# Input layer norm of a hybrid attention and convolution layer: the transposes of 128-token blocks by DMA in place of PE and ACT

### Which function is being tuned?

```python
# x: (16, 2048, 1024) float32
def _layer_norm(x, g, b):
    mu = jnp.mean(x, axis=-1, keepdims=True)
    var = jnp.mean(jnp.square(x - mu), axis=-1, keepdims=True)
    return (x - mu) * lax.rsqrt(var + LN_EPS) * g + b

def _hybrid_layer(x, w_in, ...):
    h = x @ w_in                                  # (.., 9 * 1024)
    q, k, v, z_sb, c_val, c_gate, z_cv, g_sb, g_cv = jnp.split(h, SPLIT_POINTS, axis=-1)
    o_sb = _stick_breaking_attention(q, k, v)     # 16 heads of 64, causal
    y_sb = (o_sb * silu(z_sb)) @ w_sb_proj
    u = conv31(c_val * sigmoid(c_gate))           # causal, depthwise
    u = silu(_layer_norm(u, conv_ln_g, conv_ln_b))
    y_cv = (u * silu(z_cv)) @ w_cv_proj
    merged = sigmoid(g_sb) * y_sb + sigmoid(g_cv) * y_cv
    return _layer_norm(ALPHA * x + merged @ w_out, ln_g, ln_b)

def reference(x, ...):
    h = _layer_norm(x, ln_in_g, ln_in_b)          # the input layer norm
    return _hybrid_layer(h, ...)                  # DEPTH = 1
```

### What was edited?

SyncE issues one DMA transpose per block, from `hbs` straight into `hT`, in the loop that loads the blocks: the transpose of block k-4 follows the load of block k. PE's transposes and ScalarE's copies are gone. GpSimd waits for the transpose of the block three earlier before it writes a buffer of `hbs` again, and SyncE waits for all transposes before the barrier.

```diff
@@ sp_prog
-                for tb in range(NB):
-                    g = s * NB + tb
-                    if g >= NXT:
-                        e.wait_ge(s_t1, g - NXT + 1)
-                        e.wait_ge(s_mv, g - NXT + 1)
-                    e.dma_start(out=xts[g % NXT], in_=x_d[s, tb * 128:(tb + 1) * 128, :]).then_inc(s_x[g % NXT], 16)
+                for k in range(NB + 4):
+                    if k < NB:
+                        g = s * NB + k
+                        if g >= NXT:
+                            e.wait_ge(s_t1, g - NXT + 1)
+                            e.wait_ge(s_mv, g - NXT + 1)
+                        e.dma_start(out=xts[g % NXT], in_=x_d[s, k * 128:(k + 1) * 128, :]).then_inc(s_x[g % NXT], 16)
+                    if k >= 4:
+                        tb = k - 4
+                        g = s * NB + tb
+                        e.wait_ge(s_hb, g + 1)
+                        e.dma_start(out=hT3[:, :, tb * 128:(tb + 1) * 128], in_=hbs[g % NHB],
+                                    transpose=True).then_inc(s_ltr[g % NHB], 16)
+                for j in range(NHB):
+                    e.wait_ge(s_ltr[j], 16 * (((s + 1) * NB - 1 - j) // NHB + 1))
@@ pool_prog
                     if g >= NHB:
-                        e.wait_ge(s_ltr, g - NHB + 1)
+                        e.wait_ge(s_ltr[g % NHB], 16 * (g // NHB))
@@ pe_prog
-                for tb in range(NB):
-                    g = s * NB + tb
-                    b = tb % 2
-                    e.wait_ge(s_hb, g + 1)
-                    if g >= 2:
-                        e.wait_ge(s_ht, g - 1)
-                    for fc in range(NCH):
-                        ins = e.matmul(out=lg[b][:, fc * 128:(fc + 1) * 128], lhsT=hbs[g % NHB][:, fc * 128:(fc + 1) * 128],
-                                       rhs=identb[:, :], start=True, stop=True)
-                    ins.then_inc(s_ltr, 1)
@@ act_prog
-                    if 0 <= k - 8 < NB:
-                        g = s * NB + k - 8
-                        tb = k - 8
-                        e.wait_ge(s_ltr, g + 1)
-                        e.activation(out=hT3[:, :, tb * 128:(tb + 1) * 128],
-                                     in_=lg[(k - 8) % 2][:, :].rearrange("p (c t) -> p c t", c=NCH), func=AF.Copy).then_inc(s_ht, 1)
```

More of the change, by code:

```diff
@@ L245, in build_program @@
         s_hb = sem("s_hb")
-        s_ltr = sem("s_ltr")
-        s_ht = sem("s_ht")
+        s_ltr = [sem("s_ltr%d" % i) for i in range(NHB)]
         s_w = [sem("s_w%d" % i) for i in range(NWS)]
```

### What did one profiled run look like?

One profiled execution on the slowest core, in us unless ns is written; L12 is line 12 of the kernel. 1 busy time (PEld: TensorE's weight loads), 2 busy tenths in 40 slices (PEclk: granted clock), 3 DMA queues, 4 the chain that ended last, 5 costly groups with the idle time before them and its releaser, 6 DMA issues.

```text
span 3236.3 us, 48203 instructions; the slowest of 8 cores (3209.6 to 3236.3 us)
## 1 busy us (share of the span) xinstructions
PE 2529.9 (78%) x15076; PEld 1284.3 (40%) x15272; DVE 2261.8 (70%) x1979; ACT 1134.0 (35%) x1613; POOL 1814.8 (56%) x1069
## 2 busy tenths in 40 slices
PE   4588888888988995794517888889889889958843
PEld 3554444444433442341207444444445334423421
DVE  4439999999931786524972599999999128764178
ACT  2324444444411233312342344444444113342132
POOL 1427777777731477442552477777777115773436
PEclk9988998888679997897857888888885899979976
DMA  3337777775543423435242577666766433244252
GB/s 93 53 40 114 114 116 118 114 112 105 105 63 34 75 59 72 88 36 137 77 163 28 74 112 116 111 107 109 118 107 110 49 35 74 59 89 71 32 154 98
DMA packets 797976, 286.43 MB, mean 89 GB/s; under 512 B 759300, under 2 KB 779780, under 8 KB 797734
## 3 DMA queue, kind: packets, MB, share of 16 engines
q1 hardware_dynamic: 610534, 233.00, 34.0%
q0 software_dynamic: 187200, 50.34, 16.0%
HBM read 157.43 MB, written 33.55 MB: 59 GB/s over the span
## 4 chain that ended last, share of the span: by engine, by line
PE 50%; DVE 15%; DMA 12%; issue 11%; POOL 5%; ACT 4%; SPq 2%; POOLq 1%; DVEq 0%; ACTq 0%
PE lg L514 16%; PE po L514 13%; DVE U L937 7%; PE po L617 4%; PE lg L602 4%; POOL U L445 4%; DMA v_phases<-U 3%; ACT U L755 3%; PE lg L557 3%; DMA U<-w_out 2%; DMA U<-U 2%; PE lg L658 2%; PE po L658 2%; PE lg L597 2%; PE lg L599 1%
## 5 line engine op out<-in xcount | busy, mean ns | idle before, releaser
L937 DVE TENSOR_TENSOR_SCAN U<-U,po 128x1536 f32<-128x1536 f32 (+15 forms) x512 | 1221.7, 2408 | 47.1 <-ACT U L755 47.0
L445 POOL TENSOR_TENSOR U<-U 128x1536 bf16<-128x1536 f32 (+15 forms) x512 | 1022.4, 2000 | 364.7 <-DVE U L937 331.6
L755 ACT ACTIVATE U<-lg 128x1024 f32<-128x1024 f32 (+7 forms) x768 | 568.4, 775 | 553.3 <-PE lg L602 384.7
L514 PE MATMUL lg<-hT,ws 128*128 128x512 bf16 x2148 | 523.5, 398 | 139.4 <-ACT sg L805 59.5
L514 PE MATMUL po<-hT,ws 128*128 128x512 bf16 x1798 | 507.4, 428 | 71.5 <-DVE U L909 53.1
L617 PE MATMUL po<-U,R 128*64 128x128 bf16 x4352 | 390.0, 242 | 29.3 <-DMA U<-U 29.1
L514 PEld LDWEIGHTS lg<-hT,ws 128*128 128x128 bf16 x2176 | 219.1, 102 | 425.5 <-issue 194.9
L617 PEld LDWEIGHTS po<-U,R 128*64 128x64 bf16 x4352 | 298.6, 122 | 198.0 <-issue 190.4
L602 PE MATMUL lg<-U 64*128 64x384 bf16 (+3 forms) x1248 | 350.7, 386 | 0.6
L514 PEld LDWEIGHTS po<-hT,ws 128*128 128x128 bf16 x1920 | 190.8, 106 | 306.9 <-issue 146.4
L331 POOL DMA_DIRECT2D ws<-w_in x144 | 129.2, 902 | 290.9 <-PE lg L514 117.8
(11 more groups left out here) (124 smaller groups left out, 2922.1 us busy)
## 6 DMA issues: line engine op xcount, KB each, us to landing
ws<-w_in POOLq DMA_DIRECT2D x144, 256.0 KB, 5.9
U<-x SPq DMA_DIRECT2D x64, 512.0 KB, 4.6
y<-R SPq DMA_DIRECT2D x32, 512.0 KB, 2.6
U<-U SPq DMA_TRANSPOSE x512, 3.5
u_phases<-U SPq DMA_DIRECT2D x16, 512.0 KB, 2.6
U<-u_phases SPq DMA_DIRECT2D x64, 128.0 KB
v_phases<-U SPq DMA_DIRECT2D x64, 128.0 KB
U<-v_phases SPq DMA_DIRECT2D x16, 512.0 KB, 3.7
```

Source lines behind the costliest of these rows:

```text
L445: e.tensor_tensor(out=wb[g % NWB][:, 0:L], in0=PiX[g % NPIX][:, 0:L], in1=PiX[g % NPIX][:, 1:L + 1], op=ALU.subtract).then_inc(s_sub, 1)
L514: ins = e.matmul(out=acc, lhsT=wt[:, kc, :], rhs=rhs3[:, kc, t4 * 512:(t4 + 1) * 512], start=(kc == 0), stop=(kc == NCH - 1))
L755: e.activation(out=PiX[g % NPIX][:, 1 + p_ * 1024: 1 + p_ * 1024 + m], in_=lg[nqk % 2][:, 0:m], func=AF.Sigmoid, scale=-0.125).then_inc(s_ ...
L937: e.tensor_tensor_scan(out=PiX[ib][:, 1:L + 1], data0=PiX[ib][:, 1:L + 1], data1=zb, initial=1.0, op0=ALU.mult, op1=ALU.max).then_inc(s_sc ...
```

### What were the times without the change?

| | |
|---|---|
| median of 3 runs | 3240.89 us (3232.87 to 3383.38) |
| the profiled execution | 3237.93 us; span of its slowest core 3236.3 us |
| busy: PE, DVE, ACT, POOL | 78%, 70%, 35%, 56% of the span |
| chain that ended last, by engine | PE 50%; DVE 15%; DMA 12%; issue 11%; POOL 5%; ACT 4%; SPq 2% |
| mean granted clock of PE on the 8 cores | 0.844 to 0.856 |
| input layer norm, first sequence | about 41 to 120 us |
| input layer norm, second sequence | about 1645 to 1721 us |

### Faster or slower?

The kernel now needs 5.2% more time.

The changed kernel takes 3404.62 us (median of 5 runs, 3400.81 to 3468.88), before 3240.89 us: 1.0517 times as long, 95% interval 1.0475 to 1.0559. The profiled execution took 3418.23 us, its slowest core 3416.7 us.

A forecast was written before the change was run, and what follows sets the result against it. VectorE set the input layer norm's pace at 3.69 us per block; a closed chain of 11.3 us would replace it. Ten blocks at 7.6 us more, plus 8 and 2, give 86 us per sequence, 172 for two: 3,412 us, range 3,365 to 3,460.

The forecast's parts named there:

- The removed PE and ScalarE work: Input layer norm: PE transposes and ACT copies lie beside VectorE's pace; removal frees almost nothing, only the last block's exposed.
- The forecast chain: Input layer norm, from k=5: load, statistics, multiply, addition, transpose, next load; 9.55 us with free transpose, 11.3 us with it.
- the sixth block: Block 5 of each sequence's input layer norm, where the closed chain begins: 8 us more per sequence.
- the tail: End of each sequence's input layer norm: the last transpose adds 2 us.
- the three terms: Input layer norm, per sequence: ten blocks at 7.6 us more, 8 us for block 5, 2 us for the last transpose.
- The transpose's own share: SyncE's queue: the median transpose lands in 3.5 us, of which about half delays the load behind it.
- five buffers no longer hide a load: SyncE's load loop: from k=5 on the work is one closed chain, so five buffers cannot hide a load.
- The strongest way to another end: PE-bound stages: clock rises from 0.85 to 0.95, giving back some 170 us, about 3,243 us; unlikely, within 2% given 0.07.

### Why was the prediction right?

**The main cause.** The load of x for a later block stands in SyncE's queue behind a DMA transpose, and the transpose has to wait for GpSimd's addition. VectorE takes the multiplies in order behind the statistics of the block that the load brings, so load, statistics, multiply, addition and transpose issue form one closed chain: 11.01 us per block in place of 3.69. Two runs show it from both sides. With that wait alone put into the kernel before, and no DMA transpose, the kernel took 3370.07 us (1.0382 times before, against 1.0517 of the change). With all the DMA transposes kept, each two loads later in the queue, it took 3246.21 us (0.9998 times the kernel before, run again beside it).

**The removed PE and ScalarE work.** The forecast was that it frees almost nothing, since VectorE set the pace. Right in its outcome: in the middle of the stage before, VectorE was busy 34.93 of 37 us and PE 10.13, and with the transposes two loads later in the queue the time is that of before. Some 0.5 us per block of VectorE's busy time, though, was a wait for GpSimd's addition (last section), so the two engines set the pace together.

**The sum.** The forecast chain was 9.55 us with a free transpose and 11.3 us with it; measured 9.31 us with the wait alone and 11.01 us with the transpose. The forecast for the sixth block, the first whose load is held back, was 8 us more and for the tail 2 us. In the first sequence, measured between GpSimd's additions and the end of the stage, it was 7.5 us and 0.9 us. Ten blocks at 11.01 - 3.69 = 7.32 us, 7.5 and 0.9 make 81.6 us, and the stage is 81.5 us longer; the forecast had 86 us per sequence. Two sequences give 163.0 us, and the medians differ by 163.7 us, against 172 us forecast. Each of the three terms was forecast a little too long.

**The transpose's own share.** The estimate was half of a transpose's 3.5 us from issue to landing, 1.75 us. Measured: 1.70 us between the two chains (11.01 - 9.31). Of this 1.39 us lie between the transpose's issue and the load's, most of it SyncE's 1.23 us for the issue, and the rest of about 0.3 us is a load that lands somewhat later (3.81 us from its issue to its statistics in a turn of the changed kernel, 3.57 us in one with the wait alone). So most of the delay is SyncE's time for the issue, and not half of the transfer: that the guess of a half came so near is luck.

**The buffers.** The forecast said that five buffers no longer hide a load. That is true but could be read as a lack of buffers. With eight buffers in the changed kernel, the stage took 160.0 us, as with five (160.8 us): order, not space, holds the load back.

**How far back the wait must lie.** With the transpose one load later the chain closes over two blocks, and 3286.6 us were measured in the profiled execution; two loads later it closes over three, and a third of 11 us is about the step that a block took before anyway (3.69 us). That is just enough and no more: with two loads later VectorE still waited up to 1.3 us for most of the loads. The Trainium skill's page "DMA: Bandwidth & Descriptors", section "Rules for kernel authors", advises to issue a DMA early and to wait on its semaphore late, so that compute covers its fixed setup cost. For the loads this case agrees: where they are issued earlier, with the transposes two loads later, VectorE works on other blocks meanwhile and waits up to 1.3 us for a load in place of some 8 us, and the time is 0.9998 in place of 1.0517 times before.

**The clock.** The strongest way to another end was that PE, after a longer rest, is granted a higher clock. It was not: the mean granted clock of the cores was 0.844 to 0.856 before and 0.833 to 0.851 after, and on the slowest cores it was 0.85 in both behind the second layer norm.

### What carries over to other kernels?

Before a DMA that waits for a late stage is put into a queue that also feeds an early stage, follow the loop: what does the next load now wait for, and does that depend on an earlier load? If so, add up the whole turn and divide it by the number of blocks that it spans; if the quotient is above the step that a block takes anyway, issue the late DMA more loads behind; more buffers did not help here. (To issue it from another engine's queue was not tried.) The mark of the chain in this profile was that every engine was idle for most of the stretch while the DMA share was low, 0.28.

### What did the runs show of the hardware?

SyncE needs 1.23 us to issue a DMA transpose of 128x1024 bfloat16 within SBUF (1.30 and 1.36 us for the first of a sequence), against 0.44 to 0.47 us for a load of 512 KB in the same loop, and the transpose lands 3.1 us after its issue (3.0 to 3.2 over all 32).

Part of VectorE's pace before was a wait that does not show as idle time. A 128x1 operation that takes 0.16 us in the changed kernel's chain took up to 0.90 us before, when a GpSimd addition ran; from the timeline of the kernel before:

```profile
75.77 2.34 POOL L422 TENSOR_TENSOR U<-U 128x1024 bf16<-128x1024 f32 x1 [1.36 <-PE lg L544]
...
77.23 0.90 DVE L890 SCALAR_TENSOR_TENSOR nmr<-mv,rstd 128x1 f32<-128x1 f32 x1
...
101.75 3.35 DVE L895 TENSOR_TENSOR U<-U 128x1024 f32<-128x1024 f32 x1
```

The 128x1 operation ends at 78.13, and the addition at 78.11. The multiply at 101.75, begun 0.08 us after an addition, took 3.35 us in place of 1.21. The Trainium skill's page "SBUF — State Buffer", section "SBUF: two separate sides", states that a VectorE operation with two SBUF inputs and a GpSimd operation that reads SBUF lock a port pair for a whole instruction, so that the later one waits; these rows agree. This is why the 61 VectorE instructions of the middle were busy 34.93 us before and 29.75 us after: no work was taken away, but GpSimd no longer runs beside them, and the ten 128x1 operations fell from 8.86 to 1.60 us. The step of 3.69 us before can be read in the same way, though no run has tested it: the addition's 2.34 us, 1.16 us from its end to the end of the multiply that waits behind the held operation (78.11 to 79.27), and 0.20 us to the next addition (79.47) make 3.70 us.
